# Input stage handed between VectorE and ScalarE, and 65 instead of 68 converted weight tiles

## The edit

Four things change. The spread norm weights g1B are copied from PSUM by VectorE, a bank at a time as each matmul ends, and no longer by ScalarE. For the first four tiles ScalarE copies the second half of the transposes (semaphore s_hTa). In the K loop the next tile's normalization stands ahead of K_out in VectorE's order, and ScalarE runs one tile less far ahead with the statistics. The third converted tile is given to even experts from 24 on, not from 18 on: 65 tiles, with one conversion less in the K projection and two less in the router stage. The fourth quarter of the first weight tile is issued after the sixth input tile has landed.

```diff
-CONV = [(ex, j) for ex in range(2, 32) for j in ((1, 3, 5) if ex == 31 or (ex >= 18 and ex % 2 == 0) else (1, 3))]
+CONV = [(ex, j) for ex in range(2, 32) for j in ((1, 3, 5) if ex == 31 or (ex >= 24 and ex % 2 == 0) else (1, 3))]
...
-            2: [(s_qk, 11), (s_qk, 13), (s_qk, 15)],
+            2: [(s_qk, 11), (s_qk, 14)],
...
-        router_copies = [(s_o, v) for v in (25, 26, 27, 28, 29, 30)]
+        router_copies = [(s_o, v) for v in (25, 26, 27, 28)]
...
+        def hTd_count(i, half):
+
+            return i + 1 if i < 4 else 2 * i - 3 + half
...
-                        e.wait_ge(s_xs[(2, 3, 3, 4)[q]], 16)
+                        e.wait_ge(s_xs[(2, 3, 4, 0)[q]], (16, 16, 16, 32)[q])
...
-                    if i:
-                        e.wait_ge(s_hTd, 2 * i - 1 + half)
+                    if i and half and i <= 4:
+                        e.wait_ge(s_hTa, i)
+                    elif i:
+                        e.wait_ge(s_hTd, hTd_count(i - 1, half))
...
-                t = e.matmul(ps[:, n, :], ones_f[0:1, :], g1r[:, n * 512:(n + 1) * 512], start=True, stop=True)
-            t.then_inc(s_g1p, 1)
+                e.matmul(ps[:, n, :], ones_f[0:1, :], g1r[:, n * 512:(n + 1) * 512], start=True, stop=True).then_inc(s_g1p, 1)
...
+            def hT_act(i):
+                e.wait_ge(s_tp1, 2 * i + 2)
+                e.activation(out=hTall(i)[:, 8:16, :], in_=ps[:, 7, :].bitcast(BF16).rearrange("p (k n) -> p k n", n=128), func=AF.Copy).then_inc(s_hTa, 1)
...
-            e.wait_ge(s_g1p, 1)
-            for n in range(2):
-                e.activation(out=g1B[:, n * 1024:(n + 1) * 1024], in_=psf(2 * n, 2), func=AF.Copy).then_inc(s_g1c, 1)
             stats(0)
             stats(1)
-            for i in range(4):
-                stats(i + 2)
+            stats(2)
+            hT_act(0)
+            stats(3)
+            hT_act(1)
+            hT_act(2)
+            hT_act(3)
+            stats(4)
             for m in range(32):
                 if m:
                     qk_square(m - 1, (m - 1) % 4)
-                if m < 10:
-                    stats(m + 6)
+                if m < 11:
+                    stats(m + 5)
...
-            e.wait_ge(s_g1c, 2)
+            for n in range(4):
+                e.wait_ge(s_g1p, n + 1)
+                e.tensor_copy(g1B[:, n * 512:(n + 1) * 512], ps[:, n, :]).then_inc(s_g1c, 1)
+            e.wait_ge(s_g1c, 4)
...
-                for half in range(2):
+                for half in range(1 if i < 4 else 2):
...
             for i in range(4):
-                xnorm(i + 1)
+                if i < 3:
+                    xnorm(i + 1)
                 hT_dve(i)
+            xnorm(4)
...
                     hT_dve(m + 4)
+                if m < 11:
+                    xnorm(m + 5)
                 if m:
                     K_out(m - 1)
-                if m < 11:
-                    xnorm(m + 5)
```

## The program it belongs to

```python
h = rms_norm(x, norm1_g)
z = h @ w_in                       # u, v, q, k, va, forget logits, gates
y_sgu = chunked_sgu(gelu(u), gelu(v), ...) @ w_proj_sgu
y_fox = forgetting_attention(rms_norm(q), rms_norm(k), va, f_logit, ...) @ w_proj_fox
x = x + (g_sgu * y_sgu + g_fox * y_fox) @ w_out
x = x + hierarchical_moe(rms_norm(x, norm2_g), router, expert weights)   # 32 experts, top 2
```

## Where the time went without the edit

| | us |
|---|---|
| median of 3 executions (lowest to highest) | 2276.84 (2104.63 to 2278.8) |
| the profiled execution | 2121.87 |
| its span, slowest core | 2119.5 |
| TensorE busy | 1887.8 (89%) |
| VectorE / ScalarE busy | 886.8 (42%) / 458.8 (22%) |
| share of the chain that ended last: TensorE / DMA | 49% / 41% |
| DMA of expert weights in that chain (arena<-wx) | 39% |

### One profiled run, no edit

The page is one execution under the profiler, slowest core; times in us unless marked ns, Lnnn a source line. Parts: engine busy times, 40 slices in busy tenths (PEclk is TensorE's granted clock), DMA queues, the critical chain, the costliest instruction groups (busy, mean ns, idle before and its releaser), DMA issues.

```text
span 2119.5 us, 32701 instructions; the slowest of 8 cores (2102.1 to 2119.5 us)
## 1 busy us (share of the span) xinstructions
PE 1887.8 (89%) x12852; PEld 1032.7 (49%) x12852; DVE 886.8 (42%) x1365; ACT 458.8 (22%) x713; POOL 260.4 (12%) x496
## 2 busy tenths in 40 slices
PE   5899999889989999999976889888888889898886
PEld 3444444654444444444664455455455455554552
DVE  4711211220642022032452555555555555566555
ACT  5642025872330111100321011011011011110110
POOL 0001001000011100100011111111111111111110
PEclk9999999999999999999998999999999999999998
DMA  9999999999999999999999999999999999999996
GB/s 262 199 118 121 124 125 120 125 110 148 122 138 139 130 136 135 134 195 184 137 109 169 209 201 199 208 205 198 203 208 197 211 209 215 206 208 219 218 219 204
DMA packets 70517, 366.52 MB, mean 173 GB/s; under 512 B 9313, under 2 KB 9569, under 8 KB 55265
## 3 DMA queue, kind: packets, MB, share of 16 engines
q0 software_dynamic: 63888, 327.32, 94.9%
q1 hardware_dynamic: 6482, 37.12, 5.3%
HBM read 612.00 MB, written 79.69 MB: 326 GB/s over the span
## 4 chain that ended last, share of the span: by engine, by line
PE 49%; DMA 41%; DVE 4%; issue 4%; ACT 1%; POOL 1%; DVEq 0%; ACTq 0%; POOLq 0%; SPq 0%
DMA arena<-wx 39%; PE ps L676 10%; PE ps L706 5%; PE ps L517 5%; PE ps L691 5%; PE ps L499 4%; PE ps L806 3%; PE ps L620 3%; PE ps L555 3%; PE ps L590 2%; PE ps L851 2%; PE ps L570 2%; PE ps L728 1%; PE ps L572 1%; DMA arena<-xp 1%
## 5 line engine op out<-in xcount | busy, mean ns | idle before, releaser
L1293 DVE TENSOR_TENSOR arena<-arena,ps 128x1024 f32<-128x1024 f32 x256 | 312.0, 1221 | 197.2 <-PE ps L851 195.9
L806 PE MATMUL ps<-arena 128*128 128x512 bf16 x1024 | 278.7, 399 | 119.9 <-DMA arena<-wx 117.1
L851 PE MATMUL ps<-arena 128*128 128x512 bf16 x1024 | 274.2, 392 | 4.0 <-DVE arena L1293 2.5
L787 PE MATMUL ps<-arena 128*128 128x128 bf16 x4096 | 241.7, 220 | 5.2 <-DVE arena L1275 3.3
L787 PEld LDWEIGHTS ps<-arena 128*128 128x128 bf16 x4096 | 233.6, 98 | 5.8 <-issue 5.8
L806 PEld LDWEIGHTS ps<-arena 128*128 128x128 bf16 x1024 | 98.5, 101 | 268.3 <-issue 175.2
L676 PE MATMUL ps<-arena 128*128 128x512 bf16 x1024 | 223.2, 380 | 0.3 <-ACT arena L952 0.3
L432 POOL DMA_DIRECT2D arena<-wx x248 | 131.9, 542 | 703.9 <-PE ps L838 388.2
L851 PEld LDWEIGHTS ps<-arena 128*128 128x128 bf16 x1024 | 102.0, 101 | 137.1 <-issue 26.3
L676 PEld LDWEIGHTS ps<-arena 128*128 128x128 bf16 x1024 | 100.3, 98 | 122.1 <-issue 2.7
L1289 DVE CAST arena<-ps 128x1024 bf16<-128x1024 f32 x64 | 78.4, 1225 | 158.8 <-PE ps L787 158.8
(11 more groups left out here) (185 smaller groups left out, 1853.0 us busy)
## 6 DMA issues: line engine op xcount, KB each, us to landing
arena<-wx POOLq DMA_DIRECT2D x248, 512.0 KB, 20.0
wb<-wx POOLq DMA_DIRECT2D x68, 1024.0 KB, 35.8
arena<-wb POOLq DMA_DIRECT2D x68, 1024.0 KB, 26.8
arena<-wd POOLq DMA_DIRECT2D x104, 512.0 KB, 22.5
arena<-xo SPq DMA_DIRECT2D x16, 1024.0 KB, 18.0
arena<-xp SPq DMA_DIRECT2D x8, 1024.0 KB, 12.7
out<-arena SPq DMA_DIRECT2D x8, 1024.0 KB, 6.6
arena<-g2B SPq DMA_DIRECT2D x1, 1024.0 KB, 52.6
```

Of the source, the lines that this page charges most:

```text
L787: t = e.matmul(psG[:, cc * 128:(cc + 1) * 128], h2[:, j, c_ * 128:(c_ + 1) * 128], Sm[:, j, :], start=(j == 0), stop=(j == 7))
L806: t = e.matmul(ps[:, bank, :], XeT[ex % 2][:, c_, :], w3[:, k, :], start=(c_ == 0), stop=(c_ == 15))
L851: t = e.matmul(ps[:, 2 * hf + nn, :], SgT[x % 8][:, j, :], Yb[x % 4][:, n * 512:(n + 1) * 512], start=(q == 0), stop=(q == 1))
L1293: e.tensor_tensor(out=x1[:, j, hf * 1024:(hf + 1) * 1024], in0=x1[:, j, hf * 1024:(hf + 1) * 1024], in1=psf(2 * hf, 2), op=ALU.add).then_i ...
```

## Measured

Change in run time: -0.47%.

The changed kernel takes 2096.2 us (median), the kernel before in the same comparison 2105.08; the ratio is 0.9953, 95% interval 0.9941 to 0.9964, which is 9.9 us of 2105. Executions in which the cores of one die run some per cent slower than the others are left out of every ratio, but counted in the medians. The profiled execution of before, 2121.87 us, is not one of the eight timed ones and lies 17 us above their median, so the two traces differ by more than the two times do: their slowest cores by 2119.5 - 2092.7 = 26.8 us.

A forecast was written before the change was run, and what follows sets the result against it. The prediction had TensorE waiting on its operands in the input stage and on weight transfers in the expert stage. From 2108 us, -9 + 8 - 8 = -9 gave 2099 us, range 2078 to 2118.

The forecast's parts named there:

- -9 for the input stage: Input stage: matmuls needing the last tile start 3 + 5 to 6 us earlier, then TensorE is gapless; -9 us.
- +8 for three third converted tiles lost: Expert stage: a third converted tile is worth 2.7 us, and three are lost; +8 us.
- -8 for two router conversions gone: Before the expert stage's 33.15 us chain step: two router copies gone from a backed-up queue; -8 us.
- 8 us of the 12: Router copies: each reads 2 MB, some 6 us at 10 MB per 31 us; 8 of those 12 us counted.
- The first normalization: Front of input stage: four VectorE copies instead of ScalarE's should start it 4 us earlier than 18.51.
- the K matmuls: Input stage: halving VectorE's part of the first four transposes helps them begin near 29 us instead of 35.
- the last input tile: Input stage: it landed at 88.96 and, paced by the transfers, is expected 3 us sooner.
- from there TensorE is gapless: Input stage, after the matmuls needing the last tile start 3 + 5 to 6 us earlier: TensorE runs without gaps.

## Looking back

### Why the prediction hit the time, and which of its terms did not hold

The forecast was 2099 us, 9 us less, from three terms: -9 for the input stage, +8 for three third converted tiles lost, -8 for two router conversions gone. Measured were 2096.2 us against 2105.08, a ratio of 0.9953, which is 9.9 us. The time and the sign were right; the account of where it comes from was not, and that the number fits is in part luck: with the router term at the size that the traces show, the same sum gives -19.

The parts were run on two other chips, later than that comparison. On the first of them the kernel before took 2131.42 us. On the second it took 2129.56, and there the whole change ran again and took 2113.26, 16 us less and not 9.9. "Opening" is the stretch from the first matmul of the expert stage to the SiLU of expert 2.

- **Main cause: the conversions, above all the two taken from the router stage.** With the conversion part alone (65 tiles, one conversion less in the K projection, two less in the router stage, input stage as before) the kernel takes 2119.66 us against 2131.42, ratio 0.9956, and on the second chip 0.9966. With the input-stage part alone it does not gain at all: ratio 0.9997, interval 0.9971 to 1.0024. Where the same three tiles fall away but the router stage keeps its six conversions, the kernel takes 2134.03 us, 14 us more than with four there. The prediction had it the other way round, all of the gain from the input stage and none from the conversions. That these parts share the 9.9 us of the first comparison in the same way is inferred; they were not run there.
- **The router term was mis-sized: 8 us, measured 17 to 18.** The step was to count 8 us of the 12 that reading two tiles of 2 MB takes at the stage's pace. The opening lasts 78 us in the kernel before and 60 with four router conversions. The six of the kernel before took 32 to 57 us to land, and the expert loads issued around them a median of 34.6 to 44.2 us by core, where it is 21.1 to 26.0 without the two. TensorE's direct waits for loads in the opening fall from 15.5 to 4.2 us (medians of the cores). Its granted clock there is 0.95 of full speed and not 0.84, so less of it ran at the lower of the two levels, 1.2 and 2.4 GHz, and the same matmuls keep it busy for 53.8 us and not 59.3. A price from the bytes read has none of that, and not the 1 MB that each conversion also writes.
- **The lost third tiles were sized about right: +8, measured 7 to 10 us** for experts 18 to 24 (178.3 to 186.8 us in the first pair of traces, 181.1 to 187.7 in the second, and 188.2 in a kernel that lost only the third tiles against 178.0 and 179.0 in two that kept them). Taken alone, with all six router conversions kept, their loss cost 4.7 us at the end (ratio 1.0022).
- **The input stage was right in mechanism and size where it was read, and wrong in the step that carried it to the end.** The first normalization starts 4.1 us earlier, the K matmuls some 5 us earlier (30.6 and not 35.5), the last input tile lands 3 us earlier, and the last K matmul starts 10 to 11 us earlier, against 9 forecast. The failed step is "from there TensorE is gapless", as if nothing could take the time back. With the input stage alone, six of eight cores wait 2.5 to 11.6 us for a weight tile after the attention, and the opening is 82.0 us instead of 77.7; 3 of 11 us are left at the first matmul of the expert stage and none at the end. In the whole change no core waits at that tile, and 9 of the 10 to 11 us arrive at the expert stage. There they also reach the end: the whole change took 2113.26 us and the conversion part alone 2120.46 on the same chip, and seven of twelve executions of the first lie below the lowest of the second. So the input stage is worth 7 to 9 us, but only once conversions are taken away. (The input-stage part alone ran on the first chip and the whole change on the second; the conversion part alone gained on both.)
- **The whole adds up in the second comparison and not in the first.** By the traces the terms are about -9 (input), -18 (opening) and +7 to +9 (experts), some -18 to -20 us. On the chip where the whole change ran again, the spans differ by 17.3 us and the medians of the times by 16. In the first comparison the times say -9.9. The trace of the kernel before that belongs to it was of an execution 17 us above the median of its times, and which stage was shorter in the untraced executions is not known.

The Trainium skill says in "DMA: Bandwidth & Descriptors", section "Issuing engines are not separate DMA queues", that transfers started by the scalar, sync or gpsimd engine run on the same 16 DMA engines and interleave. Here GpSimd issues both the conversions and the expert loads, so no run tests that across issuing engines; that the two kinds slow each other down is shown by the landing times, a median of 44.2 us on one core with six conversions and 24.1 with four. The Trainium skill's same page gives in "Specifications" an HBM limit of about 358 GB/s for a core; the page of the profile has 326 GB/s over the whole span of the kernel before, by an estimate from the two 91% of it.

### What to carry to other kernels

Where the DMA share is near 1 in every stage, background transfers are not free even in stages where TensorE never waits: two conversions moved from the router stage to the V projection turned 17 us gained into 21 to 28 us of waiting, some 300 us later. Price such a transfer at the place where its queue meets the next urgent load, by the landing times there, and not by its bytes. And follow a gain in an early stage up to the next load whose landing does not depend on TensorE: 10 us gained at 170 us were worth nothing at 2130 as long as the traffic on the way stayed, and 7 to 9 us once it was thinned.

### What was not expected of the hardware

- The same kernel, before, had medians of 2105.08 us in one comparison and of 2131.42 and 2129.56 in two others on other chips, 1.2% more, which is over twice the effect of the change. Only times of one batch were compared.
- With two conversions of 2 MB less in flight, the 512 KB expert loads of one core landed in 24.1 us instead of 44.2 (medians), and over the eight cores TensorE's granted clock in the opening rose from 0.84 to 0.95 (medians): late loads cost some 5.5 us of slower matmuls beside the 11 us for which TensorE is shown waiting for them.
